# Experts of a Mamba/MoE layer: scatter that adds into one sum in DRAM, with the gather moved ahead

**Profile.** The page is one execution under the profiler, slowest core; times in us unless marked ns, Lnnn a source line. Parts: engine busy times, 40 slices in busy tenths (PEclk is TensorE's granted clock), DMA queues, the critical chain, the costliest instruction groups (busy, mean ns, idle before and its releaser), DMA issues.

```text
span 1664.9 us, 50092 instructions
## 1 busy us (share of the span) xinstructions
PE 1554.4 (93%) x21227; PEld 1212.2 (73%) x21227; DVE 626.7 (38%) x1336; ACT 284.6 (17%) x385; POOL 312.4 (19%) x439
## 2 busy tenths in 40 slices
PE   6898999999992999999999999999999999999992
PEld 4897888874451777788887777778677767888870
DVE  5666898863133232223222223222322222222227
ACT  4543333341111000010001000100010000100011
POOL 1000000000013122222222222222222222222220
PEclk9998999999995999999999999999999999999995
DMA  3222222334252899999999999999999999999926
GB/s 113 76 76 101 102 101 101 151 106 180 99 185 76 348 390 393 392 385 387 394 386 385 389 385 393 382 401 386 387 394 379 402 384 390 398 392 389 396 76 252
DMA packets 80425, 478.80 MB, mean 288 GB/s; under 512 B 17122, under 2 KB 17706, under 8 KB 26258
## 3 DMA queue, kind: packets, MB, share of 16 engines
q1 hardware_dynamic: 66258, 461.13, 71.0%
q0 software_dynamic: 14144, 17.37, 3.0%
HBM read 469.95 MB, written 16.97 MB: 292 GB/s over the span
## 4 chain that ended last, share of the span: by engine, by line
PE 63%; issue 2%; DVE 2%; DMA 1%; POOL 1%; ACT 0%; POOLq 0%; ACTq 0%; SPq 0%
PE bank L1397 62%; PE bank L1437 1%; DVE reg_b L1139 1%; DVE reg_x L1139 1%; DMA moe_f<-n_scratch,idx_next 1%; DMA idx_raw<-slot_table 0%; DMA expert_rows<-moe_f,idx_now 0%; POOL idx_raw L506 0%; POOL slot_table L493 0%; POOL moe_f L514 0%; DVE reg_b L1156 0%; DVE reg_x L1156 0%; DMA reg_x<-in_b_down 0%; DVE moe_f L1080 0%; POOL expert_rows L521 0%
## 5 line engine op out<-in xcount | busy, mean ns | idle before, releaser
L1397 PE MATMUL bank<-ring,moe_f 128*32 128x256 f32 x18432 | 1061.7, 380 | 28.6 <-DVE moe_f L1080 13.0
L1397 PEld LDWEIGHTS bank<-ring,moe_f 128*32 128x32 f32 x18432 | 833.8, 110 | 256.6 <-issue 109.4
L1103 DVE STREAM_TRANSPOSE moe_f<-bank 128x384 f32<-128x384 f32 x64 | 37.3, 583 | 660.2 <-PE bank L1397 646.1
L1169 PE MATMUL bank<-n_hi,w_hi 128*128 128x264 f32 (+2 forms) x640 | 199.3, 311 | 6.6 <-DVE w_lo L763 6.1
L1169 PE MATMUL bank<-n_lo,w_hi 128*128 128x264 f32 (+2 forms) x640 | 196.5, 307 | 0.0
L1169 PE MATMUL bank<-n_hi,w_lo 128*128 128x264 f32 (+2 forms) x640 | 196.2, 307 | 0.0
L521 POOL DMA_INDIRECT expert_rows<-moe_f,idx_now x96 | 96.4, 1004 | 370.0 <-ACT moe_f L721 350.5
L718 ACT ACTIVATE moe_f<-moe_f 128x384 f32<-128x384 f32 x64 | 33.5, 523 | 682.1 <-DVE moe_f L1106 612.4
L1169 PEld LDWEIGHTS bank<-n_hi,w_hi 128*128 128x128 f32 x640 | 121.5, 190 | 15.5 <-issue 8.9
L1169 PEld LDWEIGHTS bank<-n_lo,w_hi 128*128 128x128 f32 x640 | 121.5, 190 | 5.7 <-issue 0.5
L1169 PEld LDWEIGHTS bank<-n_hi,w_lo 128*128 128x128 f32 x640 | 121.5, 190 | 5.5
(11 more groups left out here) (208 smaller groups left out, 816.2 us busy)
## 6 DMA issues: line engine op xcount, KB each, us to landing
ring<-in_moe SPq DMA_DIRECT2D x384, 1024.0 KB, 6.9
ring<-in_w_in SPq DMA_DIRECT2D x24, 1024.0 KB, 4.9
ring<-in_w_out SPq DMA_DIRECT2D x10, 1024.0 KB, 4.9
ring<-acs_scratch SPq DMA_DIRECT2D x4, 1024.0 KB, 6.4
ring<-expert_rows SPq DMA_DIRECT2D x4, 1024.0 KB, 5.9
ring<-expert_rows SPq DMA_DIRECT2D x2, 2048.0 KB, 13.8
reg_vcs<-in_xT SPq DMA_DIRECT2D x4, 528.0 KB, 6.6
idx_raw<-slot_table POOLq DMA_DIRECT2D x132, 0.8 KB, 4.8
```

The source lines that it names most:

```text
L1103: v.transpose(glu.rearrange("p b (g r) -> p g b r", g=GRANULES), gate).then_inc(gate_raw, 1)
L1169: ins = mm(out, w[:, n % 2, c * P:(c + 1) * P], x[:, c, first:first + width], start=c == 0 and m == 0, stop=c == KC - 1 and m == 2)
L1397: ins = mm(out[l * LANE:(l + 1) * LANE, g * QUARTER:(g + 1) * QUARTER], x[:, at, g * LANE:(g + 1) * LANE], w[:, l * QUARTER:(l + 1) * QUAR ...
```

**Old kernel.**

| what | value |
|---|---|
| time, median of 3 runs (lowest to highest) | 1665.66 us (1663.81 to 1669.64) |
| profiled execution: its time / its span | 1666.48 us / 1664.9 us |
| TensorE busy / VectorE / ScalarE / GpSimd | 1554.4 / 626.7 / 284.6 / 312.4 us |
| expert products, L1397 | 18,432 matmuls, 1061.7 us busy |
| scatter L521, issuing on GpSimd | 96, 1004 ns each |
| gather L514, issuing on GpSimd | 99, 1053 ns each |
| weight pieces, issue to landing | 384 of 1 MB, 6.9 us |
| loads of the expert rows in the tail | 4 of 1 MB, 5.9 us; 2 of 2 MB, 13.8 us |

**Reference program.**

```python
def moe_ffn(n, router_w, router_b, w_gate_up, b_gate_up, w_down, b_down):
    ...
    top_vals, top_idx = lax.top_k(logits, TOP_K)
    gates = jax.nn.softmax(top_vals, axis=-1).astype(n.dtype)
    ...
    def run_block(args):
        tok, g, e = args
        xb = xt[tok]
        gu = xb @ w_gate_up[e] + b_gate_up[e]
        glu = jnp.minimum(gu[:, :D_FF], SWIGLU_LIMIT)
        lin = jnp.clip(gu[:, D_FF:], -SWIGLU_LIMIT, SWIGLU_LIMIT)
        act = glu * jax.nn.sigmoid(SWIGLU_ALPHA * glu) * (lin + 1.0)
        return (act @ w_down[e] + b_down[e]) * g[:, None]
    ...
    out = jnp.zeros((n_tok, d), n.dtype).at[slot_tok].add(yb.reshape(rows, d))

    h = h + moe_ffn(rms_norm(h, norm_ffn_w[l]), ...)
    h = rms_norm(h, norm_final_w)
```

**Modification.** The scatter writes with an addition (`compute_op=ALU.add`) into one DRAM tensor of 512 rows, which is first filled with the residual h2, and no longer into 4 x 512 rows. For this the gate is kept in the slot table beside the row index, and ScalarE multiplies by it as it copies out of PSUM, in three instructions instead of one. Unused slots now have the index of one of 144 spare rows behind the 512 and a gate of zero, so they are written (and added to) as well; before, they were skipped. In the loop GpSimd issues the gather of the next block first, then fetches the list of the block after, then scatters. In the tail b_down is already in SBUF, the bias products go to four pairs of banks and wait for nothing but the last copy out of PSUM (fourth tile alone), 2 MB are loaded, and one addition of that sum and the bias product makes each tile.

```diff
@@ -115,7 +115,7 @@
         n2_d = nc.dram_tensor("n2_scratch", [SEQ, D], F32).ap()
         table_d = nc.dram_tensor("slot_table", [EXPERTS * CAPACITY, 2], I32).ap()
         list_d = nc.dram_tensor("block_list", [EXPERTS, 2], I32).ap()
-        yk_d = nc.dram_tensor("expert_rows", [TOPK * SEQ, D], F32).ap()
+        acc_d = nc.dram_tensor("expert_sum", [SEQ + SPARE, D], F32).ap()
 
 
         ring = sb("ring", [P, SLOTS * PIECE])
@@ -190,7 +190,7 @@
         hit = view(late_a, 5312, EXPERTS * (BLOCKS_MAX - 1))
         hit2 = view(late_a, 5504, EXPERTS * (BLOCKS_MAX - 1))
         gm = view(late_a, 5696, TT, EXPERTS)
-        b_down = view(reg_x, 0, D)
+        b_down = view(moe_f, 6656, D)
         gT = view(late_a, 6848, TT, P)
 
         xg = view(moe_f, 5120, GRANULES, QUARTER)
@@ -199,7 +199,7 @@
         glu, up, sig = (view(moe_f, 2560 + n * FF_BLOCKS * BLOCK, FF_BLOCKS, BLOCK) for n in range(3))
         bias = view(moe_f, 6144, EXPERTS * 4 * FF_BLOCKS)
         act_h = [view(moe_f, 3712 + n * FF_BLOCKS * BLOCK, FF_BLOCKS, BLOCK) for n in range(2)]
-        yk = view(ring, 0, 3 * TOPK, D)
+        acc = view(ring, 0, TT, D)
         o_sb = [view(r, n * D, D) for r in (reg_b, reg_x) for n in range(2)]
 
 
@@ -236,7 +236,7 @@
         idx_raw = sb("idx_raw", [P, GRANULES * 2], I32)
         idx_next = sb("idx_next", [P, GRANULES * 2], I32)
         idx_now = sb("idx_now", [P, GRANULES * 2], I32)
-        lane_off = sb("lane_off", [P, GRANULES * 2], I32)
+        lane_off = sb("lane_off", [P, GRANULES], I32)
         bank = ctx.enter_context(nc.psum_tensor("bank", [P, 8, 512], F32))
 
 
...
@@ -298,6 +298,7 @@
         WOUT_SLOT = [4, 5, 0, 1, 2, 3, 4, 5]
         WOUT_USE = [1, 1, 10, 10, 6, 2, 2, 2]
         LAST_TILE = [2, 3, 4, 5, 6, 7, 0, 1]
+        BIAS_BANK = [0, 2, 6, 4]
         HELD = [11, 11, 6, 2, 2, 2] + [0] * (PIECES - SLOTS)
         Z_AT = [(0, 0), (1, 0), (0, 1), (1, 1), (2, 0), (2, 1), (3, 0), (3, 1)]
         Z_USE = [9, 9, 5, 1]
@@ -380,6 +381,8 @@
             for q in range(SLOTS, PIECES):
                 sp.dma_start(slot(q), moe_d[0, q]).then_inc(w_in[q], 16)
             for m in range(TT):
+                sp.wait_ge(h2_ready, m + 1)
+                sp.dma_start(acc_d[m * P:(m + 1) * P, :], h2[:, m, :]).then_inc(h2_out, 16)
                 sp.wait_ge(n2_ready, m + 1)
                 sp.dma_start(n2_d[m * P:(m + 1) * P, :], n2b[:, m % 2, :]).then_inc(n2_out[m % 2], 16)
                 if m + 2 < TT:
@@ -394,6 +397,7 @@
                             q = n % SLOTS
                             sp.dma_start(slot(q), moe_d[0, q]).then_inc(w_in[q], 16)
             sp.dma_start(bias, bgu_d).then_inc(bias_in, 16)
+            sp.dma_start(b_down[0:EXPERTS, :], bd_d).then_inc(bd_in, 16)
             sp.wait_ge(list_ready, 1)
             sp.dma_start(list_d, more_i[0:EXPERTS, 0:2]).then_inc(list_out, 16)
             sp.wait_ge(list_out, 16)
@@ -414,19 +418,9 @@
                     e = sp.value_load(blocks[0:1, ds(2 * j + 1, 1)], min_val=0, max_val=EXPERTS - 1)
                     pieces(j, e)
 
-            hold(piece_used, n_blocks * PIECES)
-            sp.dma_start(b_down[0:EXPERTS, :], bd_d).then_inc(bd_in, 16)
             hold(y_out, n_blocks * (16 * GRANULES))
             for m in range(TT):
-                if m >= 3:
-                    sp.wait_ge(o_sum, m - 2)
-                rows = yk_d.rearrange("(k t) d -> t k d", k=TOPK)[m * P:(m + 1) * P]
-                if 0 < m < TT - 1:
-                    sp.dma_start(yk[:, m % 3 * TOPK:(m % 3 + 1) * TOPK, :], rows).then_inc(yk_in[m % 3], 16)
-                else:
-                    for hf in range(2):
-                        sp.dma_start(yk[:, 2 * hf:2 * hf + 2, :], rows[:, 2 * hf:2 * hf + 2, :]
-                                     ).then_inc(yk_in[0] if hf == 0 else yk_half[m // (TT - 1)], 16)
+                sp.dma_start(acc[:, m, :], acc_d[m * P:(m + 1) * P, :]).then_inc(acc_in[m], 16)
             for m in range(TT):
                 sp.wait_ge(o_ready, m + 1)
                 sp.dma_start(out_d[m * P:(m + 1) * P, :], o_sb[m]).then_inc(out_out, 16)
@@ -441,7 +435,10 @@
             steps.done(g.memset(mask[:, :], 1.0))
             steps.done(g.memset(ones_bf[:, :], 1.0))
             steps.done(g.memset(pk[:, :], 0.0))
-            steps.done(g.memset(pad_tile, PAD * LANES))
+            steps.done(g.memset(pad_tile, 0))
+            steps.settled()
+            pads = pad_tile.rearrange("p (n t) -> p n t", t=2)
+            steps.done(g.iota(pads[:, :, 0], pattern=[[LANES, SPARE]], base=SEQ * LANES, channel_multiplier=0))
             steps.done(g.memset(blocks[:, :], 0))
             steps.settled()
             g.affine_select(out=ident[:, :], in_=ident[:, :], compare_op=ALU.not_equal, fill=1.0, base=0,
...
@@ -498,7 +495,8 @@
                 pool.wait_ge(s, 16 * TT // 2)
 
             n2_parts = n2_d.rearrange("t (l x) -> (t l) x", l=LANES)
-            yk_parts = yk_d.rearrange("t (l x) -> (t l) x", l=LANES)
+            acc_parts = acc_d.rearrange("t (l x) -> (t l) x", l=LANES)
+            raw, nxt, now = (x[:, :].rearrange("p (g t) -> p g t", t=2) for x in (idx_raw, idx_next, idx_now))
 
             def list_rows(base):
 
@@ -507,7 +505,12 @@
                                    table_d[ds(base, BLOCK), :].rearrange("(r g) t -> r (g t)", g=GRANULES)).then_inc(idx_in, 16)
 
             def lane_rows():
-                return g.tensor_tensor(idx_next[:, :], idx_raw[:, :], lane_off[:, :], ALU.add)
+                g.tensor_tensor(nxt[:, :, 0], raw[:, :, 0], lane_off[:, :], ALU.add).then_inc(idx_moved, 1)
+                g.tensor_copy(nxt[:, :, 1].bitcast(F32), raw[:, :, 1].bitcast(F32)).then_inc(idx_moved, 1)
+
+            def keep_rows():
+                g.tensor_copy(now[:, :, 0], nxt[:, :, 0]).then_inc(idx_moved, 1)
+                g.tensor_copy(now[:, :, 1].bitcast(F32), nxt[:, :, 1].bitcast(F32)).then_inc(idx_moved, 1)
 
             def gather():
                 for n in range(GRANULES):
@@ -518,38 +521,45 @@
 
             def scatter():
                 for n in range(GRANULES):
-                    g.indirect_dma_start(out=yk_parts, in_=y_sb[:, n, :], in_offset=None,
+                    g.indirect_dma_start(out=acc_parts, in_=y_sb[:, n, :], in_offset=None,
                                          out_offset=bass.IndirectOffsetOnAxis(
-                                             ap=idx_now[:, 2 * n + 1:2 * n + 2].bitcast(U32), axis=0),
-                                         bounds_check=TOPK * SEQ * LANES - 1, oob_is_err=False).then_inc(y_out, 16)
+                                             ap=idx_now[:, 2 * n:2 * n + 1].bitcast(U32), axis=0),
+                                         bounds_check=(SEQ + SPARE) * LANES - 1, oob_is_err=True, compute_op=ALU.add
+                                         ).then_inc(y_out, 16)
 
             list_rows(0)
             pool.wait_ge(lane_ready, LANES)
             pool.wait_ge(idx_in, 16 * LANES)
-            lane_rows().then_inc(idx_moved, 1)
-            pool.wait_ge(idx_moved, 1)
+            lane_rows()
+            pool.wait_ge(idx_moved, 2)
             gather()
             pool.wait_ge(list_in, 16)
             n_blocks = pool.value_load(blocks[0:1, 2 * LIST + 4:2 * LIST + 5], min_val=EXPERTS, max_val=LIST - 1)
+            list_rows(CAPACITY)
             pool.wait_ge(x_in, 16 * GRANULES)
-            g.tensor_copy(idx_now[:, :], idx_next[:, :]).then_inc(idx_moved, 1)
-            pool.wait_ge(idx_moved, 2)
+            keep_rows()
+            pool.wait_ge(idx_moved, 4)
+            pool.wait_ge(idx_in, 32 * LANES)
+            lane_rows()
+            pool.wait_ge(idx_moved, 6)
+            pool.wait_ge(h2_out, 16 * TT)
             pool.sem_inc(y_room, 1)
             with pool.Fori(0, n_blocks) as j:
 
-                base = pool.value_load(blocks[0:1, ds(2 * j + 2, 1)], min_val=0, max_val=EXPERTS * CAPACITY - BLOCK)
+                hold((xT_ready, j + 1))
+                gather()
+                base = pool.value_load(blocks[0:1, ds(2 * j + 4, 1)], min_val=0, max_val=EXPERTS * CAPACITY - BLOCK)
                 list_rows(base)
-                hold((idx_in, j * (16 * LANES) + 32 * LANES))
-                lane_rows().then_inc(idx_moved, 1)
-                hold((idx_moved, j * 2 + 3), (xT_ready, j + 1))
-                gather()
-
-                hold((y_ready, j + 1))
+
+                hold((y_ready, j + 2))
                 scatter()
-                hold((y_out, j * (16 * GRANULES) + 16 * GRANULES), (x_in, j * (16 * GRANULES) + 32 * GRANULES))
+                hold((idx_in, j * (16 * LANES) + 48 * LANES), (x_in, j * (16 * GRANULES) + 32 * GRANULES),
+                     (y_out, j * (16 * GRANULES) + 16 * GRANULES))
+                keep_rows()
+                hold((idx_moved, j * 4 + 8))
                 pool.sem_inc(y_room, 1)
-                g.tensor_copy(idx_now[:, :], idx_next[:, :]).then_inc(idx_moved, 1)
```

(90 more changed lines are left out.)

**Predicted.** TensorE was taken to bound the loop, with nothing gained there; the tail was to give 5 + 16 = 21 us, less about 1 us for the longer start, making 1646 us, range 1639 to 1661.

**Outcome.** Faster: a run takes 3.1% less time than it did.

The kernel after takes 1612.40 us (median of 8 runs, 1611.66 to 1614.4), against 1663.91 us before in the same comparison (8 runs): a ratio of 0.969, 95% interval 0.968 to 0.971, or 51.5 us less. The forecast was 1646 us.

What follows compares the result with a forecast made beforehand.

Steps and rivals of the forecast that it cites:

- the loop's gain: 32-block loop: TensorE, busy 788 of 800 us, sets the pace, so no time gained; only traffic is added.
- the added traffic: Loop scatter: about 0.5 MB more per block, absorbed; rival: weights late, 1 us more per block, 1678 us; slower 0.10.
- the twelve slots for weights: Loop's weight loads: the ring of twelve slots should absorb an estimated 16 GB/s over the 390 that flow.
- issuing the gather first brings nothing: Loop, GpSimd: the gather already lands before it is needed, so issuing it earlier should bring nothing.
- the slower landing: Tail: gated copies and adding scatter take about 1 us longer; loads issued at about 1624 us, against 1622.7 before.
- The tail: After the loop, on the path to the end: 21 us gained, 5 from an earlier start and 16 from fewer passes.
- an earlier first addition: Tail: VectorE's first addition starts near 1628.5 us, against 1633.6 before; 5 us gained.
- one pass per tile in place of four: Tail, VectorE: one pass of 1.2 us per tile replaces 1.28 + 3.93 us; four times 4 us, 16 us gained.
- The start: Before the first gather: a split gate and index on GpSimd make the start about 1 us longer.

**Why the time fell by 51.5 us where 20 were forecast.**

**The main cause is the adding form of the scatter's DMA, and it was not in the forecast.** In the kernel before, TensorE stopped for about 1.08 us per block behind the three plain indirect DMAs of the scatter; with the adding form it stops for 0.01 us, and a block takes 32.64 us in place of 33.68, 33 us over 32 blocks. It is shown by taking the addition alone out of the kernel after: 1645.6 us, 33 us more, with 141 short stops in 800 us where the kernel after has 70. The plain gather does the same to TensorE, 1.50 us per block; without it in the loop the kernel took 1571.2 us and a block 31.1 us.

**The step that failed is the loop's gain, put at nothing.** That TensorE sets the pace was right; that it ran at full pace was the error. The forecast read "788 of 800 us busy" as an engine with nothing left to win, and asked of the loop only whether the added traffic would hurt. The loop gave 33.2 us. A matmul's record lasts 379 ns where one starts every 58 ns, so the records overlap and cover most of a short stop: with the 138 stops TensorE was idle for only 12 of the 800 us. The number of matmuls in the stretch, 13,719 against 14,152 after, is what tells. The forecast used no wait of the weight loads either, where these 138 stops, together 69.8 us, stood in the trace before; the timeline shows them behind the indirect DMAs.

**The traffic did no harm, as forecast, but the size of it isn't shown.** The forecast took the scatter's added reading and writing as an estimated 16 GB/s over 390, to be absorbed by the twelve slots for weights. In the stretch from 700 to 1500 us the loop moved 403 GB/s after, and TensorE never waited for weights. Most of that rise is not the scatter's: 12 pieces of 1 MB in 32.64 us in place of 33.68 are 12 GB/s more. And the profile's bytes don't hold what the addition reads: GpSimd's queue moved 21.55 MB in the kernel after with the adding and with the plain scatter alike. What the addition costs the DMA engines shows in their time, 6.7% of the span for that queue against 3.7%. The limit is near, though: without the gather, the pieces and the scattered rows would have needed an estimated 417 GB/s at 31.1 us a block (12.58 + 0.39 MB). The engines moved 406, and in the last eight blocks TensorE waited and a block took 31.9 us.

**That issuing the gather first brings nothing was right only for a plain scatter.** Alone in the kernel before, the order gave 1666.7 us against 1661.8. But the adding scatter issues more slowly (1.6 us each against 1.0) and lands later, and in the old order the list and the gather wait for it: with the addition and the old order the kernel before took 1720.6 us, with both 1634.8. The new order is what lets the adding scatter gain. The forecast counted the slower landing in the tail alone.

**The tail was sized well.** The forecast was 5 us from an earlier first addition and 16 us from one pass per tile in place of four; measured were 4.1 and 16.1. The adding scatter put the loads off more than thought: they are issued 10.0 us behind the last copy out of PSUM, against 6.8 before and a forecast of about 8; they landed sooner than thought, and the first addition came 3.6 us behind their issue. With a plain scatter in the kernel after, the tail was another 2.6 us shorter (26.1 us). That this kernel took 1645.6 us, almost the 1646 forecast for the whole change, is partly luck: it was measured beside a kernel before of 1661.8 us, so it gained 16.2 us, and its shorter tail stands beside blocks that were 0.1 us longer than before.

**The start** was to be 1 us longer and was 1.9 us shorter; across the kernels of this study the first expert product began between 535.5 and 538.1 us, and no run isolates why.

**What stays open** is by what path an indirect DMA of GpSimd stops TensorE, and why the adding form doesn't. The stops of 0.6 us move with the issue of the plain indirect DMAs, and they are gone where those are taken away. The moving of the data doesn't start them: in the trace of the kernel after, all 63 stops behind the gather from 700 to 1490 us (loads more than 0.35 us apart) began before the gather's first data packet, which came 4.2 to 4.4 us behind the first issue. The Trainium skill, page "SBUF — State Buffer", section "SBUF: two separate sides", says that a DMA and an engine's access to SBUF don't slow each other and that TensorE's port waits for nobody. No run here shows whether the stops have to do with SBUF at all. Two differences of the adding form are in the traces, and neither was tested by itself: its DMAs are issued 1.9 us apart where the plain ones are 1.3 us apart, and it moved all of its data in packets of 1 KB where the plain form moved most in packets of 4 KB.

**What to carry to other kernels.**

An engine that the profile calls busy can still lose several per cent: compare its instructions per stretch with the pace that it keeps undisturbed, and read the short gaps of its weight loads against the timeline of GpSimd's DMAs. In this loop, bound by TensorE, plain indirect DMAs had a price on TensorE itself, 1.1 us for three scatters and 1.5 us for three gathers, whether or not anyone waited for their data; the adding form had none. It lands later, though, so nothing that the next block needs should be queued behind it.

**What the runs showed of the hardware.**

- Three plain indirect DMAs of 128 x 1 KB stop TensorE's weight loads mostly two or three times for about 0.6 us each; nearly all of these stops begin 2 to 4 us behind the first one's issue. Adding ones, and GpSimd's direct DMAs of 0.8 KB, don't. For the gather, indices in or out of range make no difference (1613.1 against 1612.4 us).
- An adding scatter takes 1.6 us to issue where a plain one takes 1.0. In the loop GpSimd then waited 9.7 us on average for it to land (233.1 us in 24 waits), for the plain one of the kernel before 5.6 us (133.8 us in 24).
- The core's DMA engines sustained 403 to 406 GB/s over 800 us; at the upper figure the weights began to come late.
- A TensorE that had stood for 4.3 us ran at a granted clock of 0.56 for the next 3.8 us (1.00 in the 5 us before).
